# The second layer's first norm: turned residual times the weight column, and the token factor put on after the first projection chunk

## The edit

In the second layer the residual `h` is turned by TensorE before the norm, a half tile as soon as VectorE has added it: two of the four turns between and after the last scatters, two between the quarters of the first projection chunk. VectorE multiplies the turned PSUM tile with the norm's weight as a column for each partition and writes it to `x_raw`. The first chunk (values) is projected from `x_raw`; ScalarE puts `rstd` on as it copies the result. A product of ones with a diagonal matrix spreads `rstd` along a row in PSUM, and VectorE writes `xT = x_raw * rstd` in two passes for all other chunks. The broadcast load of that norm's weight is gone, and a constant tile that nothing used is gone from the constants. Semaphore counts follow.

```diff
+H_BANK = (2, 3, Y_BANK[0], Y_BANK[1])
...
+        rstd_diag1 = at(1024, NT, P)
+        junk = [at(1536, D), at(5120, D)]
...
-            gains = [ln_mix[0:1], ln_ffn[0:1], ln_mix[1:2], ln_ffn[1:2], ln_final.rearrange("(a d) -> a d", a=1)]
+            gains = [ln_ffn[0:1], ln_ffn[1:2], ln_final.rearrange("(a d) -> a d", a=1)]
...
             def load_gain(n):
-                if n > 1:
-                    act.wait_ge(s_xn, 5 * (n // 2) + 2 * (n % 2) - 2)
+                if n:
+                    act.wait_ge(s_xn, 3 * n)
                 act.dma_start(gain, gains[n].broadcast_to((P, D))).then_inc(s_gain, 16)
...
-                    if what == "copy" and not by_dve(l, n):
+                    if what == "copy" and l and n == 0:
+                        act.wait_ge(s_proj[l], 1)
+                        for t in range(NT):
+                            act.wait_ge(s_rs, 2 * 2 * l + t + 1)
+                            ins = act.activation(vC[:, t, 0:CW], PS[:, 6, t * CW:(t + 1) * CW], ACT.Copy, scale=rstd[:, t:t + 1])
+                        ins.then_inc(s_pa[l], 1)
+                    elif what == "copy" and not by_dve(l, n):
...
-                        turn_copy(3 * l - 1, t)
...
-                act.wait_ge(s_used[l], KEPT * CHUNKS + OUT_CHUNKS + ONCE)
-                load_gain(2 * l + 2)
+                if l + 1 == DEPTH:
+                    act.wait_ge(s_used[l], KEPT * CHUNKS + OUT_CHUNKS + ONCE)
+                    load_gain(DEPTH)
...
-                    squares(2 * l + 2, t, xn[:, t])
+                    squares(2 * l + 2, t, junk[t])
...
-                    norm(2 * l)
                     for t in range(NT):
-                        turn_copy(3 * l - 1, t)
+                        dve.wait_ge(s_rs, 2 * 2 * l + t + 1)
+                        dve.tensor_scalar(rstd_diag1[:, t], ident, rstd[:, t:t + 1], None, ALU.mult).then_inc(s_dg, 1)
+                    dve.wait_ge(s_hgain, 4)
+                    dve.wait_ge(s_rb, l + 1)
+                    for half in range(2):
+                        ks = slice(half * NK // 2, (half + 1) * NK // 2)
+                        dve.tensor_tensor(xT[:, ks], x_raw[:, ks], PS[:, Y_BANK[2], 0:SEQ].unsqueeze(1).broadcast_to((P, NK // 2, SEQ)),
+                                          ALU.mult).then_inc(s_xs, 1)
...
-                for q in range(4):
+
+                def summed(q):
                     t, cols = q // 2, slice(512 * (q % 2), 512 * (q % 2) + 512)
                     dve.wait_ge(s_sca[l], q + 1)
                     dve.tensor_tensor(h[:, t, cols], PS[:, Y_BANK[q]], h[:, t, cols], ALU.add).then_inc(s_add[l], 1)
+
+                def gained_turn(q):
+
+                    t, b = q // 2, q % 2
+                    dve.wait_ge(s_hturn, q + 1)
+                    dve.tensor_tensor(x_raw[:, 4 * b:4 * b + 4, t * P:(t + 1) * P], PS[:, H_BANK[q]].rearrange("p (k n) -> p k n", k=4),
+                                      gain_col[:, NK + 4 * b:NK + 4 * b + 4].unsqueeze(2).broadcast_to((P, 4, P)), ALU.mult)\
+                        .then_inc(s_hgain, 1)
+
+                for q in range(3):
+                    summed(q)
+                if l + 1 < DEPTH:
+                    gained_turn(0)
+                summed(3)
+                if l + 1 < DEPTH:
+                    for q in range(1, 4):
+                        gained_turn(q)
                 dve.wait_ge(s_add[l], 4)
...
-                src = x_gained if l == 0 and pos < 2 else xT
+                src = x_gained if l == 0 and pos < 2 else x_raw if l and pos == 0 else xT
...
-                if l == 0 and pos == 2 and quarter < 2:
-                    pe.wait_ge(s_xs, quarter + 1)
+                if pos == 2 - l and quarter < 2:
+                    pe.wait_ge(s_xs, 2 * l + quarter + 1)
...
-                        last = mm(bank[:, half * CW:(half + 1) * CW], xT[:, k, half * P:half * P + P], w[:, k, :],
+                        last = mm(bank[:, half * CW:(half + 1) * CW], src[:, k, half * P:half * P + P], w[:, k, :],
...
-            def rstd_along():
+            def rstd_along(l):
 
                 pe.wait_ge(s_kon, 16)
                 for t in range(NT):
-                    pe.wait_ge(s_dg, t + 1)
-                    last = mm(PS[:, 0, t * P:(t + 1) * P], ones, rstd_diag[:, t], start=True, stop=True)
+                    pe.wait_ge(s_dg, NT * l + t + 1)
+                    last = mm(PS[:, Y_BANK[2] if l else 0, t * P:(t + 1) * P], ones, (rstd_diag1 if l else rstd_diag)[:, t], start=True, stop=True)
                 last.then_inc(s_rb, 1)
+
+            def turn_h(q):
+
+                t, b = q // 2, q % 2
+                pe.wait_ge(s_add[0], q + 1)
+                for kk in range(4):
+                    last = nc.tensor.transpose(PS[:, H_BANK[q], kk * P:(kk + 1) * P], h[:, t, (4 * b + kk) * P:(4 * b + kk + 1) * P], ident)
+                last.then_inc(s_hturn, 1)
...
-                        if l and (n, quarter) in ((0, 0), (0, 2)):
-                            turned(quarter // 2)
+                        if l and n == 0:
+                            pe.wait_ge(s_hgain, quarter + 1)
                         project_tile(l, n, quarter)
-                        if l == 0 and (n, quarter) == (0, 3):
-                            rstd_along()
+                        if l and n == 0 and quarter < 2:
+                            turn_h(2 + quarter)
+                        if (n, quarter) == (0, 3 - l):
+                            rstd_along(l)
...
                 for q in range(4):
                     scatter(q, final=True)
+                    if l + 1 < DEPTH and q >= 2:
+                        turn_h(q - 2)
 
             for l in range(DEPTH):
-                if l:
-                    for t in range(NT):
-                        pe.wait_ge(s_xn, 5 * l - 2 + t + 1)
-                        turn(t)
                 mixer(l)
                 late = range(EARLY, NK)
                 if l == 0:
...
-    consts = np.zeros((P, 4 * P + SEQ), np.float32)
+    consts = np.zeros((P, 3 * P + SEQ), np.float32)
     consts[:, 0:P] = np.eye(P)
-    consts[:, P:2 * P] = np.eye(P)[::-1]
-    consts[:, 2 * P:3 * P] = np.triu(np.ones((P, P)), 1)
-    consts[:, 3 * P:4 * P] = 1
-    consts[:, 4 * P:] = 1 + np.arange(SEQ)
+    consts[:, P:2 * P] = np.triu(np.ones((P, P)), 1)
+    consts[:, 2 * P:3 * P] = 1
+    consts[:, 3 * P:] = 1 + np.arange(SEQ)
...
-    return {"x_turned": inputs["x"][0].T.reshape(NK, P, SEQ).transpose(1, 0, 2), "gain_column": inputs["ln_mix"][0].reshape(NK, P).T,
+    return {"x_turned": inputs["x"][0].T.reshape(NK, P, SEQ).transpose(1, 0, 2), "gain_column": inputs["ln_mix"].reshape(DEPTH * NK, P).T,
```

More of the change, by code:

```diff
@@ L208, in build @@
         h = sb("h", [P, NT, D])
-        acts = sb("acts", [P, 2 * NT * D + 4 * P + SEQ])
+        acts = sb("acts", [P, 2 * NT * D + 3 * P + SEQ])
         bias = sb("bias", [P, C_HEADS, SEQ])
@@ L213, in build @@
         wr = sb("wr", [P, NK, ROUTES])
-        br_gain = sb("br_gain", [P, DEPTH * ROUTES + NK])
+        br_gain = sb("br_gain", [P, DEPTH * ROUTES + DEPTH * NK])
         br = br_gain[:, 0:DEPTH * ROUTES].rearrange("p (l n) -> p l n", l=DEPTH)
@@ L224, in build @@
         xT = acts[:, NT * D:2 * NT * D].rearrange("p (k n) -> p k n", k=NK)
-        kon = acts[:, 2 * NT * D:2 * NT * D + 4 * P + SEQ]
+        kon = acts[:, 2 * NT * D:2 * NT * D + 3 * P + SEQ]
         sorted_x = [acts[:, NT * D:2 * NT * D], acts[:, 0:NT * D]]
@@ L230, in build @@
         ident = kon[:, 0:P]
-        flip = kon[:, P:2 * P]
-        before = kon[:, 2 * P:3 * P]
-        ones = kon[:, 3 * P:4 * P]
+        before = kon[:, P:2 * P]
+        ones = kon[:, 2 * P:3 * P]
         def at(base, *shape):
@@ L306, in build @@
         top8 = sm[:, 104:112]
-        gain_col = br_gain[:, DEPTH * ROUTES:DEPTH * ROUTES + NK]
+        gain_col = br_gain[:, DEPTH * ROUTES:DEPTH * ROUTES + DEPTH * NK]
         left = sm[:, 112:114]
@@ L340, in build @@
         s_known = sem("counts_copied")
+        s_hturn, s_hgain = sem("h_turned"), sem("h_gained")
         s_gain, s_ss, s_ms, s_rs, s_xn = sem("gain_in"), sem("squares"), sem("mean_sq"), sem("rstd"), sem("normed")
@@ L479, in _ @@
                     chunk(l, 1, 1, m)
-                sp.wait_ge(s_xn, 5 * l + 3)
+                sp.wait_ge(s_xn, 3 * l + 3)
                 chunk(l, KEPT, KEPT, OUT_CHUNKS + 1 + IN_BIAS)
@@ L500, in _ @@
                 t, cols = q // 2, slice(q % 2 * D // 2, (q % 2 + 1) * D // 2)
-                sp.wait_ge(s_xn, DEPTH * 5 - 2 + q + 1)
+                sp.wait_ge(s_xn, DEPTH * 3 + q + 1)
                 sp.dma_start(out[0, t * P:(t + 1) * P, cols], xn[:, t, cols]).then_inc(s_final, 16)
@@ L544, in pick_rows @@
                     pool.tensor_copy(now_w, comb[:, :, experts]).then_inc(s_now[l], 1)
-                    pool.tensor_copy(now_slots, kon[:, bass.ds(i // PAIRS * SLOTS + 4 * P, SLOTS)]).then_inc(s_now[l], 1)
```

(31 more changed lines are left out.)

## What the kernel has to compute

```python
def rms_norm(x, g):
    xf = x.astype(jnp.float32)
    y = xf * lax.rsqrt(jnp.mean(xf * xf, axis=-1, keepdims=True) + RMS_EPS)
    return (y * g.astype(jnp.float32)).astype(x.dtype)

def chunk_band_mixer(xn, w_in, w_out, rel_table):      # the second layer's mixer, 16 heads of 64
    q, k, v = jnp.split(xn @ w_in, 3, axis=-1)         # w_in: 1024 x 3072
    ...
    s = jnp.einsum('bqhd,bkhd->bhqk', qc, kc) * scale + bias[None]
    p = masked_softmax(s, valid[None, None, None, :]).astype(vc.dtype)
    ...
    return y @ w_out

def hier_moe(xn, w_rg, b_rg, w_re, b_re, w_gate, w_up, w_down):
    ...                                                # one group of 4, two of its 8 experts, for each token
    for e in range(N_EXPERTS):                         # 32
        h = jax.nn.silu(xt @ w_gate[e]) * (xt @ w_up[e])
        y = y + combine[:, e:e + 1] * (h @ w_down[e])

def reference(x, ...):
    h = x                                              # 1 x 256 x 1024, float32
    for l in range(DEPTH):                             # 2 layers
        xn = rms_norm(h, ln_mix[l])
        if l % 2 == 0:
            h = h + diff_sparse_mixer(xn, ...)
        else:
            h = h + chunk_band_mixer(xn, c_w_in[o], c_w_out[o], c_rel_bias[o])
        xn = rms_norm(h, ln_ffn[l])
        h = h + hier_moe(xn, ...)
    return rms_norm(h, ln_final)
```

## Baseline

| | before |
|---|---|
| median of 3 runs | 1207.47 us (1205.79 to 1208.45) |
| profiled execution, its time / span | 1210.58 us / 1208.8 us |
| TensorE matmul busy | 1120.8 us (93% of the span) |
| weight load busy | 502.1 us (42%) |
| VectorE / ScalarE / GpSimd busy | 223.4 / 233.9 / 114.1 us |
| DMA | 444.90 MB, mean 368 GB/s |
| chain that ended last | TensorE 64%, DMA 29%, VectorE 4%, ScalarE 1%, issue 1% |

### Its profile

How to read it: one execution, slowest core, us unless ns; L and a number is a source line. 1 busy time by engine, 2 the same in 40 slices (tenths; PEclk the granted TensorE clock), 3 DMA queues, 4 the chain that set the end, 5 groups by cost and what they waited for, 6 DMA issues and landing times.

```text
span 1208.8 us, 13856 instructions
## 1 busy us (share of the span) xinstructions
PE 1120.8 (93%) x4978; PEld 502.1 (42%) x4978; DVE 223.4 (18%) x582; ACT 233.9 (19%) x534; POOL 114.1 (9%) x303
## 2 busy tenths in 40 slices
PE   7999989999999888888799999899999998888886
PEld 5776543333333323333287765333333333322332
DVE  2765450000000000000213334400000000000002
ACT  2144141111211111111112231411112111111111
POOL 0002111100010000000000000200001100000000
PEclk9999999999999999999999999999999999999999
DMA  7974579999999999999997354799999999999994
GB/s 262 375 280 183 218 301 411 429 414 426 428 428 428 430 428 428 428 426 429 422 349 290 115 208 151 317 409 429 413 429 428 427 430 428 427 429 428 428 428 185
DMA packets 49018, 444.90 MB, mean 368 GB/s; under 512 B 9613, under 2 KB 14793, under 8 KB 17225
## 3 DMA queue, kind: packets, MB, share of 16 engines
q1 hardware_dynamic: 47608, 441.66, 88.2%
q10 hardware_dynamic: 1360, 2.56, 0.6%
HBM read 443.12 MB, written 1.09 MB: 367 GB/s over the span
## 4 chain that ended last, share of the span: by engine, by line
PE 64%; DMA 29%; DVE 4%; ACT 1%; issue 1%; SPq 0%; POOL 0%; DVEq 0%; POOLq 0%; ACTq 0%
PE PS L1426 22%; DMA places<-in_moe_w_up 17%; PE PS L1435 13%; DMA places<-in_moe_w_gate 11%; PE PS L1189 7%; PE PS L1442 7%; PE PS L1313 5%; PE PS L1193 4%; PE PS L1201 1%; PE PS L1268 1%; DMA acts<-in_consts 1%; PE PS L1297 1%; PE PS L1397 1%; PE PS L1461 1%; DVE bias L845 1%
## 5 line engine op out<-in xcount | busy, mean ns | idle before, releaser
L1426 PE MATMUL PS<-places,mix 128*64 128x512 f32 x1984 | 440.9, 594 | 50.2 <-DMA places<-in_moe_w_up 34.6
L1426 PEld LDWEIGHTS PS<-places,mix 128*64 128x64 f32 x1984 | 142.1, 137 | 343.1 <-issue 282.2
L1435 PE MATMUL PS<-places,gain_att 128*64 128x512 f32 x992 | 223.2, 603 | 3.6 <-ACT gain_att L751 3.6
L737 ACT ACTIVATE mix<-acts (+3 forms) x152 | 86.4, 569 | 233.5 <-PE PS L1426 214.8
L1435 PEld LDWEIGHTS PS<-places,gain_att 128*64 128x64 f32 x992 | 69.2, 138 | 136.0 <-issue 131.5
L1442 PE MATMUL PS<-mix 128*128 128x512 f32 x256 | 123.3, 605 | 1.7 <-ACT mix L753 1.7
L1116 DVE TENSOR_TENSOR mix<-PS,mix 128x512 f32<-128x512 f32 x32 | 22.1, 692 | 464.2 <-PE PS L1426 453.8
L1189 PE MATMUL PS<-acts,places 128*128 128x256 f32 x448 | 103.1, 384 | 0.0
L1189 PEld LDWEIGHTS PS<-acts,places 128*128 128x128 f32 x448 | 83.3, 190 | 14.3 <-issue 3.1
L552 POOL TENSOR_SCALAR mix<-drop 128x64 f32<-128x64 f32 x128 | 72.4, 582 | 0.0
L517 POOL TENSOR_TENSOR sm<-sm 128x1 f32<-128x1 f32 x32 | 6.2, 194 | 687.2 <-PE PS L1468 687.0
(11 more groups left out here) (190 smaller groups left out, 605.1 us busy)
## 6 DMA issues: line engine op xcount, KB each, us to landing
places<-in_moe_w_gate SPq DMA_DIRECT2D x56, 2048.0 KB, 26.2
places<-in_moe_w_down SPq DMA_DIRECT2D x54, 2048.0 KB, 33.6
places<-in_moe_w_up SPq DMA_DIRECT2D x52, 2048.0 KB, 31.4
places<-in_moe_w_gate SPq DMA_DIRECT2D x16, 1024.0 KB, 10.5
places<-in_moe_w_up SPq DMA_DIRECT2D x16, 1024.0 KB, 7.3
places<-in_moe_w_down SPq DMA_DIRECT2D x16, 1024.0 KB, 9.4
places<-in_c_w_in SPq DMA_DIRECT2D x12, 1024.0 KB, 20.7
places<-in_ab_w_in SPq DMA_DIRECT2D x8, 1024.0 KB, 13.6
```

The source lines that it names most:

```text
L737: act.activation(dst[:, blocks, 0:SLOTS], src[:, blocks, 0:SLOTS], ACT.Copy).then_inc(s_xg[l], 1)
L1426: last = mm(PS[e * SLOTS:(e + 1) * SLOTS, 2 + part, :], xg[:, k, e * SLOTS:(e + 1) * SLOTS], w[e][:, kk, :], start=(k == 0), stop=(k == NK ...
L1435: last = mm(PS[e * SLOTS:(e + 1) * SLOTS, 6 + b, :], hidT[:, k, e * SLOTS:(e + 1) * SLOTS], w[e][:, 512 * b:512 * b + 512], start=(k == 0) ...
```

## Forecast, written ahead of the run

The prediction took the serial chain between the layers, where TensorE waits for the normed tokens, as the bound. Its terms, 4.3 + 1.2 - 0.3 = 5.2 us of gain, led to 1202.3 us, range 1199.8 to 1205.0.

## Measured

New time over old: 0.9956, so close to no change.

The changed kernel takes 1203.93 us (median of 14 runs, 1201.63 to 1208.38); the kernel before, run beside it, took 1209.8 us (14 runs, 1205.79 to 1214.66). The ratio is 0.9956, with an interval of 0.9943 to 0.9968: 0.44% faster, or 5.3 us (3.9 to 6.9) of 1209.8. The two medians by themselves lie 5.87 us apart, inside that interval. Executions of one kernel differ by up to 9 us, and the longer ones show the lower mean granted clock: of 32 executions of the kernel before, timed beside the experiments, the shortest took 1205.93 us at 0.996 and the longest 1214.04 us at 0.987.

The account below looks back on a forecast made before the run.

Parts of the forecast that it names:

- TensorE's wait for the residual, squares, factor, norm and copy: Between the layers: 6.25 us from the last scatter's end to the first projection chunk, in which TensorE only turns normed tokens.
- The 4.3 us forecast for that stretch: Between the layers: the first projection chunk would end near 610.3 us instead of 614.6, a gain of 4.3 us.
- The four quarters of the first chunk: First projection chunk of the second layer: four quarters of 2 us each on TensorE, 8.01 us in all.
- The four turns and the small product: TensorE around the first chunk: turns of about 0.5 us each and a small row product of some 0.4 us.
- The 6.25 us without a projection: TensorE from 600.35 to 606.60 us, only turning normed tokens; after the change the turns would need only the residual.
- TensorE wouldn't wait at the second chunk: Second chunk: scaling passes of 1.28 us each done near 609.8 and 611.1 us, the second needed near 612.2; no wait.
- all behind follows TensorE: From the first projection chunk on: an earlier start shifts all that follows; the second layer's expert loads keep the gain.
- The 1.2 us for the norm weight's broadcast load: First layer's expert loads: 0.52 MB fewer at some 425 GB/s takes about 1.2 us off.
- The prediction took 0.3 us off: Second layer's first logits: bias lands at 627.7 us, wanted about 628, near enough to cost some tenths; 0.3 in the sum.
- The way to a slower end: DVE's longer chain makes TensorE wait more than 4.3 us and loads hold the rest: about 1210 us, slower at 0.03.

## Review

### Why the prediction was right, and where its terms were off

The main cause: in the second layer the first projection chunk no longer waits for the token factor and the tiles scaled with it. The stretch from the last scatter of the first layer to the second projection chunk shrank from 17.76 to 12.62 us, and nothing behind it gave that back (594.36 us from there to the span's end before, 593.88 after). With that chunk projected from scaled tiles again, and all four turns still made ahead of the norm, the stretch was 17.89 us and the ratio to the kernel before 0.9998 (0.9981 to 1.0016), against 0.9956 (0.9943 to 0.9968) for the whole change. With the dropped bytes loaded again and only the work between the layers changed, the ratio was 0.9962 (0.9942 to 0.9982). Of the 5.14 us, some 3.2 are waits and a turn, less the work that was added, and 1.9 are a slower clock of TensorE behind those waits; that division is read from the traces before and after, and no run shows it separately.

- Time and direction were right: 1202.3 us forecast, with 1199.8 to 1205.0 as the range, and 1203.93 us measured; a gain of 5.2 us forecast, counted from 1207.47, and 5.3 us (3.9 to 6.9) measured.
- That TensorE's wait for the residual, squares, factor, norm and copy was what bounded the kernel between the layers, right: the chain before went through VectorE, ScalarE, GpSimd and VectorE for 4.56 us, and after the change it stays on TensorE.
- The 4.3 us forecast for that stretch were too few; it was 5.14. The prediction's own terms add up to 610.8 us for the end of the first chunk, not to the 610.3 that it wrote, so they were worth 3.8 us, and its sum 4.7 instead of 5.2.
- The term that was mis-sized is TensorE's work after the change. The four quarters of the first chunk were put at 2 us each from that chunk's 8.01 us before, and they took 1.73. The old chunk was no measure of its work: it followed the waits, and TensorE was granted a clock of 0.50 at 606 to 608 us and 0.88 at 608 to 610, where after the change it is 1.00. That is 7.80 - 4 x 1.73 = 0.88 us, a gain that the prediction didn't have. The four turns and the small product came cheaper too, 5 x 0.44 = 2.20 us where the prediction had about 2.45.
- The 6.25 us without a projection that the prediction took away were not all waits and work, either: the second turn in them took 1.88 us, where eight transposes take 0.87 us at a clock of 1.00 in the same trace. That 1.01 us of slow clock was counted without being seen.
- The sum of the chain by pieces: 4.56 us of waits and 0.87 us for the last turn go, 1.01 and 0.88 us come from the clock, four turns (4 x 0.44) and the product that spreads the token factor along a row (0.44) are added: 4.56 + 0.87 + 1.01 + 0.88 - 1.76 - 0.44 = 5.12 us.
- That TensorE wouldn't wait at the second chunk, right: the scaling passes took 2.35 us for both, and the matmuls went on without a gap. It was luck in part: the forecast left 0.5 us between the first pass and the second chunk (609.8 and 610.3), and the first pass was done near 606.8 us, less than 0.1 us before the chunk's first weights were loaded at 606.83.
- That all behind follows TensorE, the second layer's expert loads too, right: 10.36 us of TensorE work added in this stretch made the kernel 10.2 us slower than the changed one, give or take 2.5.
- The 1.2 us for the norm weight's broadcast load of 0.52 MB that was dropped: not shown for the one load. Six such loads cost 5.6 us, give or take 2.6, or about 0.9 each; taking out one, together with the constants, moved the ratio by 0.0006, less than its uncertainty.
- The prediction took 0.3 us off because the load of the attention bias would land late, just when the first logits want it. That was wrong: VectorE did wait 2.51 us for the bias, but the first logits came 0.80 us after the start of their scores instead of 0.62, and TensorE had other tiles to work on. From the second chunk to the first experts of that layer it took 149.63 us before (614.44 to 764.07) and 149.62 after (607.02 to 756.64).
- The way to a slower end, a longer VectorE chain that stops TensorE, did not come about here. Where the first chunk does wait for the scaled tiles, that chain stops TensorE for 1.42 us at the diagonal matrices of the token factor and 1.38 us at the first scaling pass, and the gain is gone, but the kernel isn't slower than before (0.9998).

That the forecast total came within a tenth of the measured gain is luck, for its misses offset each other: the stretch brought 0.84 us more than the forecast 4.3, by a clock that the prediction didn't see and in spite of a slip of 0.5 us in its addition, the bias cost nothing instead of 0.3 us, and the bytes may have brought less than 1.2.

### What to carry to other kernels

A per-token factor commutes with a projection, so the first matmuls after a norm can start on unscaled data and have the factor put on when PSUM is read; the statistics then run behind useful work. Turning the data earlier brought nothing here while the same matmul still waited for the last link of the statistics: follow the chain to the instruction that TensorE waits for, and remove that wait. When a gap of TensorE is closed, take the price of the work behind it from a place where the granted clock is 1.00, since the gap may have slowed the rows that follow it: that cost goes with the gap and belongs on the gain's side.

### What the runs showed of the hardware

Short gaps cost a second time through the clock. In the kernel before, TensorE waited 2.57 and 0.91 us for the normed tokens: it was busy for 0.35 of the 2 us from 600 us on, then for 1.08 and 1.09 of the next two windows, in part with turns; the granted clock then fell to 0.50, eight transposes that take 0.87 us at 1.00 took 1.88, and a chunk that takes 6.92 us took 7.80. In the kernel whose first chunk waited for scaled tiles, two waits of 1.42 and 1.38 us were followed by 0.58 and 0.57 for four microseconds and a chunk of 8.86 us. In the four kernels without such a wait, with the turns between the quarters, it stayed at 1.00 in this stretch. The Trainium skill ("TensorE: Matmul & The Clock Gate", section "What's actually happening") says that the slow clock is the default and that activity releases it; the trace agrees, with 0.50 behind the waits and 1.00 where there are none.

The loads' stages wander. In three executions with the same first layer the last scatter started at 591.01, 594.23 and 594.40 us, which is 429.58, 432.75 and 431.82 us after the first experts, so a difference of two or three microseconds between two single profiles in a stretch bound by loads is no evidence of a cause; the 12.62 us between the layers, in which TensorE waits for nobody, came out the same in three kernels.
